# Mixed quads of experts in two classes, with the unused rows and the result addresses worked out elsewhere

**Profiler page.** One profiled execution on the slowest core, in us unless ns is written; L12 is line 12 of the kernel. 1 busy time (PEld: TensorE's weight loads), 2 busy tenths in 40 slices (PEclk: granted clock), 3 DMA queues, 4 the chain that ended last, 5 costly groups with the idle time before them and its releaser, 6 DMA issues. The chain is left out here.

```text
span 1925.1 us, 26336 instructions
## 1 busy us (share of the span) xinstructions
PE 1654.7 (86%) x10132; PEld 868.7 (45%) x10132; DVE 632.5 (33%) x1043; ACT 298.3 (15%) x545; POOL 471.5 (24%) x579
## 2 busy tenths in 40 slices
PE   6998998679989999999899579999999887654756
PEld 4544555679756665555445233344443222211222
DVE  4015603225487634000147622222222221111137
ACT  1003302212254311000012011111111110000001
POOL 0000002113211201111015434444444333322144
PEclk9998998989999999999898689999999998887778
DMA  9731105980011111241300076889999999999867
GB/s 377 289 131 45 48 22 183 416 340 4 18 41 42 41 43 53 94 161 63 148 33 23 2 277 246 300 297 390 391 390 390 405 399 402 358 375 382 319 247 298
DMA packets 112327, 408.20 MB, mean 212 GB/s; under 512 B 15015, under 2 KB 15816, under 8 KB 111722
## 3 DMA queue, kind: packets, MB, share of 16 engines
q1 hardware_dynamic: 87166, 330.09, 44.9%
q0 software_dynamic: 25072, 76.82, 10.4%
HBM read 333.57 MB, written 73.29 MB: 211 GB/s over the span
## 5 line engine op out<-in xcount | busy, mean ns | idle before, releaser
L2324 PE MATMUL ps_gu_b<-slots,proj 128*64 128x512 f32 (+2 forms) x1536 | 389.9, 622 | 98.9 <-DMA slots<-we_up 86.5
L1262 PE MATMUL ps_merge<-hT_back,merge_ring 128*128 128x512 f32 (+1 forms) x1024 | 287.0, 436 | 8.3 <-ACT merge_gate L1353 4.5
L2324 PEld LDWEIGHTS ps_gu_b<-slots,proj 128*64 128x64 f32 (+2 forms) x1536 | 136.6, 147 | 319.8 <-issue 319.8
L2225 POOL DMA_INDIRECT proj<-h_dram,idx_b x216 | 208.1, 964 | 59.9 <-issue 54.2
L1262 PEld LDWEIGHTS ps_merge<-hT_back,merge_ring 128*128 128x128 f32 x1024 | 160.2, 192 | 134.3 <-issue 129.3
L2311 PE MATMUL ps_y_b<-slots,proj 128*64 128x512 f32 (+2 forms) x768 | 189.2, 596 | 10.7 <-ACT proj L2371 9.5
L2425 DVE TENSOR_TENSOR proj<-proj,ps_gu_b 128x256 f32<-128x256 f32 x52 | 21.9, 421 | 530.7 <-ACT proj L2362 530.7
L2232 POOL DMA_DIRECT2D y_dram<-proj x52 | 30.6, 588 | 374.9 <-ACT proj L2367 284.7
L2311 PEld LDWEIGHTS ps_y_b<-slots,proj 128*64 128x64 f32 (+2 forms) x768 | 65.3, 141 | 121.1 <-issue 107.1
L617 PE MATMUL ps_in<-hT,w_tiles 128*128 128x128 f32 (+1 forms) x384 | 110.4, 449 | 6.2 <-PEq L110 6.2
L1230 POOL TENSOR_TENSOR merged<-merged,merge_part 128x640 f32<-128x640 f32 x23 | 37.9, 1649 | 229.0 <-DVE merge_part L1426 229.0
(11 more groups left out here) (458 smaller groups left out, 1981.8 us busy)
## 6 DMA issues: line engine op xcount, KB each, us to landing
slots<-we_gate SPq DMA_DIRECT2D x64, 1024.0 KB, 9.9
slots<-we_up SPq DMA_DIRECT2D x64, 1024.0 KB, 13.8
slots<-we_down SPq DMA_DIRECT2D x128, 512.0 KB, 12.7
y_dram<-const SPq DMA_DIRECT2D x9, 4096.0 KB, 36.6
y_dram<-proj POOLq DMA_DIRECT2D x52, 512.0 KB, 7.1
wmod<-w_mod SPq DMA_DIRECT2D x6, 4096.0 KB, 21.2
merge_ring<-w_merge SPq DMA_DIRECT2D x32, 640.0 KB, 3.9
w_tiles<-w_mix SPq DMA_DIRECT2D x22, 512.0 KB, 3.5
```

The costliest lines, as they stand in the source:

```text
L1262: mm = pe.matmul(logit(b)[:, lo:hi], w[:, f % 2, k * P:(k + 1) * P], hT[:, k, lo:hi], start=(k == 0), stop=(k == KD - 1))
L2225: pool.indirect_dma_start(xg[:, b, g * D // Q:(g + 1) * D // Q], None, quarters, bass.IndirectOffsetOnAxis(ap=idx[:, b, g:g + 1], axis=0)) ...
L2324: mm = pe.matmul(ps_gu[lo:hi, b, :].rearrange("p (c n) -> p c n", c=2), xT[:, b, k, lo:hi], w_gu[:, s, k // 4, :, k % 4, :], start=(k == 0 ...
```

**Starting point.**

| | before |
|---|---|
| median of 3 runs | 1922.72 us |
| the profiled execution, its own time | 1927.0 us |
| its span in the profile | 1925.1 us |
| PE busy | 1654.7 us (86%) |
| DVE busy | 632.5 us (33%) |
| POOL busy | 471.5 us (24%) |
| ACT busy | 298.3 us (15%) |
| HBM read, written | 333.57 MB, 73.29 MB |
| mean granted TensorE clock | 0.932 |

**Computes.**

```python
_, idx = lax.top_k(jnp.where(emask, sel, -jnp.inf), TOP_K)          # 8 of 64 experts for each token
...
xb = t_pad[tok]
hb = jax.nn.silu(xb @ wg[e]) * (xb @ wu[e])                         # 1024 -> 256, gate and up
return (hb @ wd[e]) * g[:, None]                                    # 256 -> 1024
...
shared = swiglu(t, p['ws_gate'], p['ws_up'], p['ws_down'])
return (routed + shared).reshape(B, L, D)
```

**Change tried.** A quad is now made of ranks g, 16+g, 32+g and 48+g. There are two classes of rounds: a large quad gives its four experts 6, 4, 4 and 2 strips (4 blocks), a small one 4, 3, 3 and 2 (3 blocks); quads above a limit of the small class make the large ones, rounded up to an even number. The result buffer grows from 112 to 174 blocks, and its 134 blocks beyond the 40 are written during the merge, 6 after each tile's load from the fifth tile on, instead of 72 blocks during the RWKV scan. The list of rows is fetched in two parts, the second at the start of the experts' stage, and the rows of the choices are worked out on VectorE between the steps of the first laps of the experts.

```diff
...
-                spare_rows = m.y_dram[MIN_BLOCKS * P:, :].rearrange("(r p) d -> p r d", p=P)
-                for r in range(0, MAX_BLOCKS - MIN_BLOCKS, 8):
-                    sp.dma_start(spare_rows[:, r:r + 8, :], m.const[:, 0:D].unsqueeze(1).to_broadcast([P, 8, D])
-                                 ).then_inc(rows_defined, 16)
...
+                unused = m.y_dram[MIN_BLOCKS * P:, :].rearrange("(r p) d -> p r d", p=P)
+
+                def define(r, n):
+                    sp.dma_start(unused[:, r:r + n, :], m.const[:, 0:D].unsqueeze(1).to_broadcast([P, n, D])
+                                 ).then_inc(rows_defined, 16)
+
+                to_define, step = MAX_BLOCKS - MIN_BLOCKS, 6
                 for f in range(2, NF):
                     tile(f)
+                    if f >= 4 and (f - 4) * step < to_define:
+                        define((f - 4) * step, min(step, to_define - (f - 4) * step))
...
-MIN_BLOCKS, MAX_BLOCKS, MAX_ROUNDS = T * TOP_K // P, 112, 28
-ROOM = 6 * STRIP
+MIN_BLOCKS, MAX_BLOCKS, MAX_ROUNDS = T * TOP_K // P, 174, 44
+IDX_BLOCKS = MAX_BLOCKS + 2
+LARGE, SMALL = (6, 4, 4, 2), (4, 3, 3, 2)
+ROUND_LARGE, ROUND_SMALL = sum(LARGE) // 4, sum(SMALL) // 4
...
-                pe.wait_ge(row_ok, 1)
-                pe.matmul(ps_r[:, 256:256 + N_EXP], ones, tmp[:], start=True, stop=True).then_inc(row_mm, 1)
                 gate_up(2)
                 down(1)
+                pe.wait_ge(row_ok, 1)
+                pe.matmul(ps_r[:, 256:256 + 2 * N_EXP], ones, flat(diag2), start=True, stop=True).then_inc(row_mm, 1)
...
+                by = lambda ap, *shape: ap.to_broadcast([P, *shape])
+                ch.link(dve.tensor_tensor(over[:], by(by_rank[:, 0:1, :], 4, N_EXP),
+                                          given(C_LIMIT, 4 * N_EXP).rearrange("p (r e) -> p r e", r=4), ALU.is_gt))
+                ch.link(dve.tensor_reduce(above[:], over[:].rearrange("p r (j g) -> p r g j", j=4), AX.X, ALU.max))
+                ch.link(dve.tensor_reduce(limits[:], above[:, 0, :], AX.X, ALU.add))
+                ch.link(dve.tensor_scalar(even[:], given(C_EVEN, QUADS // 2), limits[:], None, ALU.is_lt))
+                ch.link(dve.tensor_reduce(half[:], even[:], AX.X, ALU.add))
+                ch.link(dve.tensor_scalar(half[:], half[:], 1.0, None, ALU.max))
+                ch.link(dve.tensor_scalar(large[:], given(C_IOTA, QUADS), 0.5, half[:], ALU.mult, ALU.is_lt))
+                ch.link(dve.tensor_reduce(rounds[:], above[:, 1:4, :].rearrange("p r g -> p g r"), AX.X, ALU.add))
+                ch.link(dve.tensor_scalar(rounds[:], rounds[:], 1.0, None, ALU.add))
+                ch.link(dve.scalar_tensor_tensor(out=blocks[:], in0=large[:], scalar=float(ROUND_SMALL), in1=rounds[:],
+                                                 op0=ALU.add, op1=ALU.mult))
+                for lane, of in enumerate((blocks, blocks, rounds)):
+                    ch.link(dve.tensor_tensor_scan(ends[:, lane, :], ones[:, 0:QUADS], of[:], 0.0, ALU.mult, ALU.add))
...
+                ch.link(dve.tensor_scalar(list_row8[:], list_row8[:], 0.0, float(PARTS - 1), ALU.max, ALU.min))
+                ch.link(dve.scalar_tensor_tensor(out=list_row8[:], in0=found[:, 0:2, :], scalar=float(PARTS), in1=list_row8[:],
                                                  op0=ALU.mult, op1=ALU.add))
-                dve.tensor_copy(m.list_row[:], list_row4[:]).then_inc(list_rows, 1)
+                dve.tensor_copy(m.list_row[:], flat(list_row8)).then_inc(list_rows, 1)
...
-                flat8 = pos8[:].rearrange("p t j -> p (t j)")
-                ch.link(dve.tensor_tensor(wide5[:], flat8.unsqueeze(1).to_broadcast([P, 3, NT * TOP_K]),
-                                          given(C_STEP, 3).unsqueeze(2).to_broadcast([P, 3, NT * TOP_K]), ALU.is_ge))
-                ch.link(dve.tensor_scalar(wide5[:], wide5[:], float(3 * ROOM), None, ALU.mult))
-                for r in range(3):
-                    ch.link(dve.tensor_add(flat8, flat8, wide5[:, r, :]))
+                ch.link(dve.tensor_copy(m.iota_e, iota_e))
                 dve.wait_ge(row_mm, 1)
-                ch.link(dve.tensor_copy(first_row[:], ps_r[:, 256:256 + N_EXP]))
-                for t in range(NT):
-                    ch.link(dve.tensor_mul(wide[:], eq[:, t], row(first_row[:], TOP_K)))
-                    ch.link(dve.tensor_reduce(addr[:, t, :], wide[:], AX.X, ALU.add))
-                    ch.link(dve.tensor_add(addr[:, t, :], addr[:, t, :], pos8[:, t, :]))
-                ch.link(dve.tensor_copy(m.y_row[:], addr[:]))
+                ch.link(dve.tensor_copy(m.first_cap, ps_r[:, 256:256 + 2 * N_EXP].rearrange("p (c e) -> p c e", c=2)))
...
+                for g in range(Q):
+                    pool.indirect_dma_start(m.list_u[:, g * STRIP:(g + 1) * STRIP], None,
+                                            m.list_dram.rearrange("(r p) c -> r (p c)", p=STRIP),
+                                            bass.IndirectOffsetOnAxis(ap=m.list_row[:, Q + g:Q + g + 1], axis=0)
+                                            ).then_inc(list2_in, 16)
...
+                pe.wait_ge(list2_ok, 1)
+                pe.wait_ge(s_hs_ok, 2)
+                for g in range(Q):
+                    mm = pe.transpose(ps_sgu[:, g // 2, g % 2 * P:(g % 2 + 1) * P], list_f[:, g].rearrange("p q j -> p (q j)"),
+                                      ident)
+                mm.then_inc(list2_turn, 1)
...
-                def rounds(strips, many, lap, v):
+                def rounds(sizes, many, lap, v):
+                    of_strip = sum(((s,) * n for s, n in enumerate(sizes)), ())
+                    per = len(of_strip) // Q
                     before = None
-                    for n in range(strips * many):
-                        arrivals = 32 * v + 32 * (n // strips + 1)
-                        slots = tuple((n % strips * Q + g) // strips for g in range(Q))
+                    for n in range(per * many):
+                        arrivals = 32 * v + 32 * (n // per + 1)
+                        slots = of_strip[n % per * Q:(n % per + 1) * Q]
...
-                with pe.Fori(0, n_six) as i:
-                    rounds(6, 1, 3 * i, i)
-                with pe.Fori(0, n_four) as i:
-                    rounds(4, 1, lap_four + 2 * i, r_four + i)
-                with pe.Fori(0, n_three) as i:
-                    rounds(3, 2, lap_three + 3 * i, r_three + 2 * i)
-                with pe.Fori(0, n_two) as i:
-                    rounds(2, 1, lap_two + i, r_two + i)
+                n_large, n_small = count(pe, N_LARGE, 2, MAX_ROUNDS), count(pe, N_SMALL, 1, QUADS // 2)
+                lap_small, r_small = count(pe, LAP_SMALL, 4, MAX_BLOCKS // 2), count(pe, N_LARGE, 2, MAX_ROUNDS)
+                with pe.Fori(0, n_large) as i:
+                    rounds(LARGE, 1, 2 * i, i)
+                with pe.Fori(0, n_small) as i:
+                    rounds(SMALL, 2, lap_small + 3 * i, r_small + 2 * i)
...
+                def rows_of(t):
+                    ch.link(dve.tensor_tensor(m.wide, row(m.iota_e), m.idx_e[:, t, :].unsqueeze(2).to_broadcast(
+                        [P, TOP_K, N_EXP]), ALU.is_equal))
+                    for n, to in enumerate((at_row, at_cap)):
+                        ch.link(dve.tensor_mul(m.product, m.wide, row(m.first_cap[:, n, :])))
+                        ch.link(dve.tensor_reduce(to[:, t, :], m.product, AX.X, ALU.add))
+
+                def rows_done():
+                    ch.link(dve.tensor_add(at_row[:], at_row[:], pos8))
+                    ch.link(dve.tensor_tensor(turns3[:], at_cap[:], pos8, ALU.is_le))
+                    for r in (2, 3):
+                        ch.link(dve.scalar_tensor_tensor(out=m.product[:, 0:NT, 0:TOP_K], in0=at_cap[:], scalar=float(r), in1=pos8,
+                                                         op0=ALU.mult, op1=ALU.is_le))
+                        ch.link(dve.tensor_add(turns3[:], turns3[:], m.product[:, 0:NT, 0:TOP_K]))
+                    ch.link(dve.scalar_tensor_tensor(out=at_cap[:], in0=at_cap[:], scalar=float(ROUND_LARGE * P), in1=turns3[:],
+                                                     op0=ALU.subtract, op1=ALU.mult))
+                    ch.link(dve.tensor_sub(at_row[:], at_row[:], at_cap[:]))
+                    ch.link(dve.tensor_copy(m.y_row[:], at_row[:]))
...
+                dve.wait_ge(list2_in, 64)
+                dve.tensor_copy(m.list_f, m.list_u.rearrange("p (g j) -> p g j", g=4).unsqueeze(2).to_broadcast(
+                    [P, 4, 4, P // 4])).then_inc(list2_ok, 1)
+                dve.wait_ge(list2_turn, 1)
+                ch.link(dve.tensor_scalar(idx_all[:, P:IDX_BLOCKS, :].rearrange("p r g -> p g r"),
+                                          ps_sgu[:].rearrange("p a (b r) -> p (a b) r", b=2)[:, :, 0:HALF2],
+                                          float(Q), m.vec[:, QUAD:QUAD + 1], ALU.mult, ALU.add))
                 swish(0, 0)
+                rows_of(0)
```

(107 more changed lines are left out.)

125 lines of the change are left out of this document (57 added, 68 removed).

**Effect.** The edit saved 4.1% of the run time.

The changed kernel takes 1843.65 us (1842.56 to 1846.18, 4 runs) against 1922.15 us before; the ratio is 0.9594, with a 95% interval of 0.9577 to 0.961. That is 78.5 us less, where 33 had been forecast.

A forecast was written before the change was run, and what follows sets the result against it. Experts' rounds were taken as bound alternately by TensorE and weight transfers: 705 us to about 675, a gain of 30, plus 3 us credited at routing's end, merge writes free. Forecast 1890 us, range 1872 to 1911.

The forecast's parts named there:

- The rounds: Experts' stage: each round priced by its slower side, TensorE or weights; 705 us becomes about 675, a gain of 30.
- The mechanism: Experts' rounds: wide quads bound by TensorE at 250 GB/s, narrow ones by weights; mixed, transfers must run near their limit throughout.
- both sums: Experts' rounds: 705 us for the old order, about 675 us for the new.
- The allowance: Experts' rounds: another 12 us, as transfers must run near their limit throughout, also while the first rounds fill.
- The writes: Merge: 70 MB of writes need 174 us at 403 GB/s, under 287 us of matmuls, and cost nothing.
- Routing's end: End of routing: ten wide VectorE operations fewer, first gather behind four more list fetches; 3 us credited.
- The path by which the kernel was to end slower: Merge: writes at half rate make each of 23 tiles wait about 8 us for weights, some 2070 us in all.

The follow-up runs named there:

- the old quads and two other parts of the change: Kernel before with unused blocks written during the merge and the small product behind the shared expert's tiles, old quads, list and row work kept: 1879.42 us, ratio 0.9766.

**Why the prediction was right in direction and far too small.**

The forecast was a gain of 33 us, to 1890 us; measured were 78.5 us, to 1843.65 us. The main cause of what was missed is the RWKV scan: taking 37.7 MB of writes out of it saved 37 us, and with that part of the change alone the kernel went from 1922.06 to 1885.14 us. About as much, 30 to 33 us, came from the mixed quads in the experts' rounds, and 19 us from the end of routing and the start of the rounds; the merge gave back 9 us.

**The rounds: right in mechanism and, partly by luck, in size.** The forecast priced each round by its slower side, 44.5 us of TensorE for four blocks or about 39 us of transfers for a round of three: 657 us for six large and ten small rounds, 668 for eight and eight. With 12 us more for filling it said 675 against 705 for the old order, a gain of 30. The rounds took 649.1 us against 682.3, a gain of 33.2. With the old quads and two other parts of the change they still took 679.4 us, so 30 us of it are the quads' and not those of an earlier start. There were six large and ten small rounds, so 54 blocks instead of 52. The mechanism was as stated: in the windows from 1150 to 1520 us transfers run at 371 to 406 GB/s, where the old wide rounds left them at 250. But both sums were too high, by 26 and 23 us, and the errors cancel in the difference. From the first gate and up of a round to that of the next, the new rounds cost nearly what they were priced at, 44.7 us for a large one and 38.1 for a small one on average; the old ones cost less, 43.2 us for a round of four blocks, 37.1 for one of three and 38.2 for one of two, priced at 44.5, 39 and 39.7. The allowance was not needed, since at 1150 us transfers already ran at 384 GB/s, and without it the sums for six large rounds would have said a gain of 48. What is left in the rounds is little: by an estimate, the weights of 64 experts and the rows of 54 blocks, 258 MB, need 640 us at the measured 403 GB/s.

**The writes: the step that failed.** The forecast asked only whether the merge could hide 70 MB (174 us of transfers at 403 GB/s under 287 us of matmuls, so no cost) and gave the scan no term at all for losing them. Two things were wrong in it. First, the old writes were not free where they were. They keep the DMA engines full at 413 GB/s, and during that time TensorE did 1446 matmuls in 80 us instead of 2408, with pauses of 0.8 to 3.0 us, 6.3 to 7.5 us apart, that no semaphore explains. TensorE's instructions come in 16 KB packets that stand among the DMA records; the packets were 5.9 to 7.7 us apart during the writes and about 4.1 us otherwise. Each is good for 256 matmuls and weight loads, and every pause ends 1.2 to 1.6 us after a packet's end. With 70.3 MB written in the scan of the changed kernel it took 62 us more, and with the 37.7 MB copied from HBM instead of SBUF the scan stayed as slow, so it is neither one fixed wait nor the reading of SBUF. That the packets set the pace is read from the trace, from the equal work for each and from pauses that end with them. A packet's own transfer was no longer than without the writes (0.9 to 1.0 us); it started later. What holds it back no run isolated. The Trainium skill, page "Runtime: NRT & Kernel Launch", section "Instruction fetch mechanics", says that instructions are streamed in 16 KiB blocks of 256 and that the cost of crossing a block is "mostly hidden"; the trace agrees with the block, and contradicts the hiding where short matmuls meet full DMA engines.

Second, the merge did pay, but little: 9.1 us. It is one wait of TensorE that grew, from its waits in the merge, before and after (us in total, times, longest):

```profile
PE ps_merge L1262 <- DMA merge_ring<-w_merge: 2.3, 1, 2.3
...
PE ps_merge L1267 <- DMA merge_ring<-w_merge: 11.4, 1, 11.4
```

SyncE's timeline in the changed kernel shows what stood before those weights:

```profile
773.16 0.44 SPq L1183 DMA_DIRECT2D y_dram<-const  x1
773.71 0.48 SPq L1206 DMA_DIRECT2D proj<-w_out  x1
774.23 10.19 SPq L1207 DMA_DIRECT2D proj<-x_sample  x1
784.46 4.77 SPq L1208 DMA_DIRECT2D proj<-x_prompt  x1
789.28 1.20 SPq L1178 DMA_DIRECT2D merge_ring<-w_merge  x1
```

A chunk of writes of 3 MB, the output weights (4 MB) and the two inputs (2.6 MB) were issued in a row at 773 us, and the next tile's weights only at 789.28 us, for SyncE was held 10.19 us over the first input. In the kernel before the same issue took 0.58 us. With 72 blocks the writes were over before that point, and the merge kept its length. So mean rates were a sound test for the merge, apart from one collision in the order of issue.

**Routing's end: seen, and mis-sized.** The forecast credited 3 us, ten wide VectorE operations less against four more list fetches. The list is turned 14.7 us earlier, measured from the output projection's end, and the first gate and up comes another 4.5 us earlier. The step overlooked was a moved line of TensorE: the product of the experts' first rows had stood before the shared expert's tile 2, so that VectorE waited 9.44 us for that tile's gate. Moving that product alone, in the kernel before, gave 1911.85 us, 10.2 us less. The rows themselves had taken 8.4 us of VectorE; worked out at routing's end in the changed kernel, by its longer formula, they cost 22.7 us, and in the laps nothing that the rounds show. Of the 4.5 us up to the first gate and up, most are a pause of the kernel before that the changed kernel does not have, 3.65 us of idle time that the profile puts down to no cause ("issue"); what ended it is open:

```profile
1150.18 2.38 PE L2324 MATMUL ps_gu_b<-slots,proj 128*128 128x512 f32 x5 [3.65 <-issue]
```

The 3.2 us in the output projection are the clock: its 160 matmuls took 630 ns on average before and 609 after, with a median of 592 in both, and in its first 40 us or so the granted clock was 0.84 and 0.91 before, 0.92 and 1.00 after.

The path by which the kernel was to end slower, writes at half rate that hold up 23 merge tiles, did not come about: one tile was held up.

**What to carry to other kernels.**

A bulk transfer that nobody waits for can still have a price where an engine issues many short instructions: look for pauses that the profile puts down to nothing ("issue") at even distances, compare them with the instruction queue's packets, and move the transfer under a stage of long instructions, such as the merge, whose matmuls take about 0.44 us each and whose packets came 16 to 47 us apart. Where rounds alternate between two limits, mixing large and small members so that no round leaves one side idle was worth 30 us here. The sum of the slower side of each round came within 8 us of the new order's 649 and was 23 us too high for the old one, so check it against the measured time of the old order before taking a difference. At a stage's end, read the order of the in-order engine: one small product that waits can hold the next tile, and through it another engine.

**What the runs showed of the hardware that was not expected.**

TensorE's instruction stream appears as a queue of its own among the DMA records, and full DMA engines slow it. With the engines full, at 405 to 413 GB/s out of SBUF or at a mean of 329 GB/s in the window of copies from HBM, its 16384-byte packets came 5.9 to 8.0 us apart instead of about 4.1, and the scan fell from 30 matmuls a us to 18. The duration of one matmul of that scan stayed at 218 ns (median) in both, so it is pauses and not slower matmuls that cost most. In the kernel before, a packet started 4.1 to 5.3 us after TensorE had begun a group of 256 matmuls and weight loads while the writes lasted, and 0.3 to 2.4 us after it behind them. In the experts' stage of the changed kernel transfers are as full (405 GB/s), but there TensorE issues only 181 matmuls and as many loads in 40 us, and no such pauses show.

The granted TensorE clock stood higher where the engine idled less: at 1680 us of the kernel before, busy 25 of 40 us, it was 0.79, a mean between its two levels of 1.2 and 2.4 GHz; in the small rounds of the changed kernel, busy 34 to 38 of 40, it was 0.91 to 1.00.
